# Decay exponents by constant selector weights from transposed sums, and the causal mask of four heads in one matmul

**Profile.** How to read it: one execution, slowest core, us unless ns; L and a number is a source line. 1 busy time by engine, 2 the same in 40 slices (tenths; PEclk the granted TensorE clock), 3 DMA queues, 4 the chain that set the end, 5 groups by cost and what they waited for, 6 DMA issues and landing times. The chain is left out here.

```text
span 1235.1 us, 30334 instructions; the slowest of 8 cores (1228.5 to 1235.1 us)
## 1 busy us (share of the span) xinstructions
PE 1087.5 (88%) x8103; PEld 646.4 (52%) x8103; DVE 886.0 (72%) x1719; ACT 843.1 (68%) x1864; POOL 414.9 (34%) x907
## 2 busy tenths in 40 slices
PE   3278879888999989998897889999999999989996
PEld 2156556566666666666664434444445444545542
DVE  2237788888887888888886449936993699369852
ACT  3178778787877777778786258846884688467731
POOL 4111434344333343443253048503640364023300
PEclk9979999999999999999999899999999999999998
DMA  9671192212212121122169869624002300221012
GB/s 163 121 101 35 40 175 80 84 60 91 74 49 83 53 96 69 53 79 75 57 128 176 160 150 160 98 69 137 1 1 85 120 1 2 86 78 35 2 46 86
DMA packets 55690, 100.66 MB, mean 82 GB/s; under 512 B 8065, under 2 KB 35641, under 8 KB 55412
## 3 DMA queue, kind: packets, MB, share of 16 engines
q0 software_dynamic: 20640, 30.07, 17.0%
q1 hardware_dynamic: 34166, 65.64, 16.4%
q10 hardware_dynamic: 718, 3.02, 0.9%
HBM read 104.09 MB, written 25.76 MB: 105 GB/s over the span
## 5 line engine op out<-in xcount | busy, mean ns | idle before, releaser
L2481 PE MATMUL ps<-hnA,WA 128*128 128x512 bf16 x1408 | 311.0, 381 | 6.3 <-DVE hnA L2246 4.0
L2239 DVE SCALAR_TENSOR_TENSOR A<-R,vecB,A 128x512 f32<-128x512 f32 x352 | 243.6, 747 | 35.4 <-ACT A L2385 28.1
L2481 PEld LDWEIGHTS ps<-hnA,WA 128*128 128x128 bf16 x1408 | 136.5, 98 | 170.0 <-issue 11.4
L1464 DVE SCALAR_TENSOR_TENSOR Acc<-Rst,vecA,Acc 128x256 f32<-128x256 f32 x384 | 171.7, 510 | 56.5 <-ACT Acc L1051 45.2
L490 PE MATMUL ps<-hnA,WA 128*128 128x256 bf16 x1280 | 173.7, 284 | 11.8 <-ACT Acc L1051 10.1
L2368 POOL COPY halo<-R 128x2 f32<-128x2 f32 x176 | 84.5, 480 | 281.0 <-ACT R L2384 274.9
L2294 PE MATMUL ps<-w_dn_sb,actT 128*128 128x512 bf16 x704 | 155.4, 379 | 1.8 <-DVE actT L2230 1.8
L490 PEld LDWEIGHTS ps<-hnA,WA 128*128 128x128 bf16 x1280 | 125.5, 101 | 40.7 <-issue 18.0
L2384 ACT ACTIVATE R<-ps 128x512 f32<-128x512 f32 x176 | 105.2, 598 | 54.5 <-PE ps L2481 41.6
L2385 ACT ACTIVATE A<-ps,vecB 128x512 f32<-128x512 f32 x176 | 136.1, 774 | 0.0
L1835 POOL COPY Rst<-halo 128x3 f32<-128x3 f32 x128 | 30.9, 243 | 292.7 <-DVE Acc L1464 277.2
(11 more groups left out here) (263 smaller groups left out, 1914.0 us busy)
## 6 DMA issues: line engine op xcount, KB each, us to landing
WA<-w_up POOLq DMA_DIRECT2D x10, 1024.0 KB, 23.0
xres<-x_p SPq DMA_DIRECT2D x16, 512.0 KB, 5.0
x2s<-xres SPq DMA_DIRECT2D x16, 512.0 KB, 2.9
WA<-x2s SPq DMA_DIRECT2D x16, 512.0 KB, 3.9
y_p<-WA SPq DMA_DIRECT2D x16, 512.0 KB, 3.3
xin<-x_p SPq DMA_DIRECT2D x14, 512.0 KB, 4.2
Hs<-st_ssm SPq DMA_DIRECT2D x48, 128.0 KB, 2.1
ssm_s<-Hs SPq DMA_DIRECT2D x48, 128.0 KB, 2.3
```

Source lines behind the costliest of these rows:

```text
L1464: e.scalar_tensor_tensor(Acc[n % 6], Rst[n % 4][:, k:k + T1], cw(k, CONV_ORDER[n % 16]), Acc[n % 6], ALU.mult, ALU.add).then_inc(*conv_dve ...
L2239: e.scalar_tensor_tensor(At(half, fc), Rt(half, fc)[:, k:k + T2], fw(k, cc), At(half, fc), ALU.mult, ALU.add).then_inc(*up_dve.did(t, fc, ...
L2481: m = e.matmul(ps[:, 2 * half + fc % 2, :].rearrange("p (a b) -> p a b", a=2), w_up_of(kc, cc), hnA[:, :, kc, :], start=kc == 0, stop=kc == 7)
```

**Old kernel.**

| what | value |
|---|---|
| time, median of 3 | 1238.13 us (1237.78 to 1239.1) |
| the profiled execution's own time | 1236.62 us |
| its span, slowest core | 1235.1 us (cores 1228.5 to 1235.1) |
| TensorE matmuls busy | 1087.5 us, 88% |
| TensorE weight loads busy | 646.4 us, 52% |
| VectorE busy | 886.0 us, 72% |
| ScalarE busy | 843.1 us, 68% |
| GpSimd busy | 414.9 us, 34% |

**Task.**

```python
acum = jnp.cumsum(dtc * a.reshape(G, R), axis=2)
diff = acum[:, :, :, None] - acum[:, :, None]
causal = jnp.tril(jnp.ones((Q, Q), dtype=bool))[:, :, None, None]
decay = jnp.exp(jnp.where(causal, diff, -jnp.inf))
cb = jnp.einsum('bclgn,bcsgn->bclsg', cc, bc)
mix = cb[..., None] * decay * dtc[:, :, None]
y_diag = jnp.einsum('bclsgr,bcsgrp->bclgrp', mix, xc)
decay_to_end = jnp.exp(acum[:, :, -1:] - acum)
chunk_states = jnp.einsum('bclgn,bclgr,bclgrp->bcgrpn', bc, decay_to_end * dtc, xc)
```

**Patch.** The cumulative sums are now also made transposed: dt*A is written four times side by side (at columns 0, 32, 64 and 96 of a row of 128, zeros between), and for each of the tile's two chunks one f32 matmul with it as weights and the triangle of ones as moving data gives the sums with heads on partitions, four copies of them. VectorE turns the copies at partitions 0, 64 and 96 into three bf16 parts (the rounded sum, the rounded rest, the rest of the rest). A constant 0/1 matrix `pick` holds, for each head, ones in the three rows of that head; broadcast along 128 columns it is the weight of one bf16 matmul per head. The mask is laid down first, for four heads at once, by one matmul of 512 columns. A group of four heads so has five matmuls in place of twelve. The two bf16 halves of dt*A and the bf16 triangle are gone.

```diff
@@ decay_mm @@
-                wait(e, dt_dve, t, "lo")
+                wait(e, dt_dve, t, "parts")
...
+            e.matmul(ps[:, 2 + k % 2, :].rearrange("p (h t) -> p h t", h=4), identb[:],
+                     bc(negtri[:].unsqueeze(1), [128, 4, 128]), start=True, stop=False, skip_group_check=True)
             for h in range(4 * k, 4 * k + 4):
-                A = ps[:, 2 + k % 2, (h % 4) * 128:(h % 4 + 1) * 128]
-                hj = j * H + h
-                e.matmul(A, bc(dtA16[t % 2][:, 0, hj:hj + 1], [128, 128]), tri16[:], start=True, stop=False)
-                e.matmul(A, bc(dtA16[t % 2][:, 1, hj:hj + 1], [128, 128]), tri16[:], start=False, stop=False)
-                m = e.matmul(A, identb[:], negtri[:], start=False, stop=True)
+                m = e.matmul(ps[:, 2 + k % 2, (h % 4) * 128:(h % 4 + 1) * 128], bc(pick[:, h:h + 1], [128, 128]),
+                             acumT[t % 2][:, j, :], start=False, stop=h % 4 == 3, skip_group_check=True)
             m.then_inc(*ssd_mm.did(c, "decay", k))
@@ small_mm, odd slots @@
-                e.matmul(ps[:, 7, 0:2 * H], tri[:], dtA[:])
-                e.matmul(ps[:, 7, 2 * H:4 * H], ones[:], dtA[:]).then_inc(*dt_mm.did(t, "acum"))
+                dtA = dtA4[:, :, 0, 0:H]
+                e.matmul(ps[:, 7, 0:2 * H].rearrange("p (j h) -> p j h", j=2), tri[:], dtA)
+                e.matmul(ps[:, 7, 2 * H:4 * H].rearrange("p (j h) -> p j h", j=2), ones[:], dtA)
+                for j in range(2):
+                    m = e.matmul(ps[:, 7, 128 + j * 128:256 + j * 128], dtA4[:, j].rearrange("p a h -> p (a h)"), tri[:])
+                m.then_inc(*dt_mm.did(t, "acum"))
@@ dt_split @@
-            e.tensor_tensor(dtA[:].rearrange("p (j h) -> p j h", j=2), dt_tok[t % 2][:].rearrange("p (j h) -> p j h", j=2),
-                            bc(a_bc[:].unsqueeze(1), [128, 2, H]), ALU.mult).then_inc(*dt_dve.did(t, "dtA"))
-            e.wait_ge(*dt_dve.after(t, "dtA"))
-            wait(e, ssd_mm, 2 * t - 3, "decay", 5)
-            e.tensor_copy(d16[:, 0, :], dtA[:]).then_inc(*dt_dve.did(t, "hi"))
-            e.wait_ge(*dt_dve.after(t, "hi"))
-            e.tensor_tensor(d16[:, 1, :], dtA[:], d16[:, 0, :], ALU.subtract).then_inc(*dt_dve.did(t, "lo"))
+            wait(e, const_dve, "dtA4")
+            for j in range(2):
+                m = e.tensor_tensor(dtA4[:, j, :, 0:H], bc(dt_tok[t % 2][:, j * H:(j + 1) * H].unsqueeze(1), [128, 4, H]),
+                                    bc(a_bc[:].unsqueeze(1), [128, 4, H]), ALU.mult)
+                m.then_inc(*dt_dve.did(t, "dtA") if j else dt_dve.did(t, "dtA", 0))
@@ dt_sums @@
-            e.tensor_copy(s[:, 0::2, :], ps[:, 7, 0:4 * H].rearrange("p (a h) -> p a h", a=2)).then_inc(*dt_dve.did(t, "acum"))
+            whole = ps[:, 7, 128:384].rearrange("p (j l) -> p j l", j=2)
+            part = acumT[t % 2]
+            wait(e, ssd_mm, 2 * t - 3, "decay", 5)
+            e.tensor_copy(part[:], whole).then_inc(*dt_dve.did(t, "first"))
+            e.tensor_copy(s[:, 0::2, :], ps[:, 7, 0:4 * H].rearrange("p (a h) -> p a h", a=2)).then_inc(*dt_dve.did(t, "sums"))
+            e.wait_ge(*dt_dve.after(t, "first"))
+            e.tensor_tensor(rest[64:128], whole[64:128], part[64:128], ALU.subtract).then_inc(*dt_dve.did(t, "acum"))
             e.wait_ge(*dt_dve.after(t, "acum"))
+            e.tensor_copy(part[64:128], rest[64:128]).then_inc(*dt_dve.did(t, "second"))
+            e.wait_ge(*dt_dve.after(t, "second"))
+            e.tensor_tensor(part[96:128], rest[96:128], part[96:128], ALU.subtract).then_inc(*dt_dve.did(t, "parts"))
@@ constants @@
-            e.tensor_copy(tri16[:], tri[:]).then_inc(*const_dve.did("tri16"))
+            e.memset(pick[:], 0.0).then_inc(*const_dve.did("pick0"))
+            e.memset(dtA4[:], 0.0).then_inc(*const_dve.did("dtA4"))
+            e.wait_ge(*const_dve.after("pick0"))
+            for a in (0, 64, 96):
+                e.tensor_copy(pick[a:a + 32, :], ident[a:a + 32, a:a + H]).then_inc(*const_dve.did(*(("pick",) if a == 96 else ("pick", a))))
```

More of the change, by code:

```diff
@@ L126, in build_pass @@
     negtri = sb(st, "negtri", [128, 128], BF16)
-    tri16 = sb(st, "tri16", [128, 128], BF16)
+    pick = sb(st, "pick", [128, H], BF16)
     vecA = sb(st, "vecA", [128, 112])
@@ L338, in build_pass @@
     nacum = [sb(pst, f"nacum{i}", [128, 2 * H]) for i in range(2)]
-    dtA = sb(pst, "dtA", [128, 2 * H])
-    dtA16 = [sb(pst, f"dtA16{i}", [128, 2, 2 * H], BF16) for i in range(2)]
+    dtA4 = sb(pst, "dtA4", [128, 2, 4, 32])
+    acumT = [sb(pst, f"acumT{i}", [128, 2, 128], BF16) for i in range(2)]
+    rest = sb(pst, "rest", [128, 2, 128])
     w2 = [sb(pst, f"w2{i}", [128, 2 * H]) for i in range(2)]
@@ L906, in _ @@
             e.wait_ge(*const_made.total())
-            e.wait_ge(*const_dve.after("tri16"))
+            e.wait_ge(*const_dve.after("pick"))
             for c in SLOTS:
@@ L1574, in dt_split @@
                 return
-            d16 = dtA16[t % 2]
             wait(e, dt_act, t, "ln")
             wait(e, dt_mm, t - 1, "acum")
-            e.tensor_tensor(dtA[:].rearrange("p (j h) -> p j h", j=2), dt_tok[t % 2][:].rearrange("p (j h) -> p j h", j=2),
-                            bc(a_bc[:].unsqueeze(1), [128, 2, H]), ALU.mult).then_inc(*dt_dve.did(t, "dtA"))
-            e.wait_ge(*dt_dve.after(t, "dtA"))
-            wait(e, ssd_mm, 2 * t - 3, "decay", 5)
-            e.tensor_copy(d16[:, 0, :], dtA[:]).then_inc(*dt_dve.did(t, "hi"))
-            e.wait_ge(*dt_dve.after(t, "hi"))
-            e.tensor_tensor(d16[:, 1, :], dtA[:], d16[:, 0, :], ALU.subtract).then_inc(*dt_dve.did(t, "lo"))
+            wait(e, const_dve, "dtA4")
[3 more added lines that the diff above has]
+                m.then_inc(*dt_dve.did(t, "dtA") if j else dt_dve.did(t, "dtA", 0))
         def dt_sums(e, c):
```

**Forecast.** The prediction took TensorE, the mixer's busiest engine, to bound the even slots, with TensorE waiting for VectorE in odd ones. Saving 11 us less some 4 us of VectorE's added work gave 7 us faster: 1231 us, range 1221 to 1240.

**Effect.** The edit cost 1.1% of the run time.

The kernel became slower: 1251.0 us (1250.88 to 1251.63) against 1238.1 us for the kernel before, a ratio of 1.0113 with a 95% interval of 1.0098 to 1.0128; the two medians by themselves give 1.0104. In some executions the cores of one die run at a lower granted clock throughout and take some per cent longer; no time, ratio or mean here includes them.

The account below looks back on a forecast made before the run.

Parts of the forecast that it names:

- TensorE's saving in the even slots: Mixer, even slots: the lighter decay groups' saving counted nearly whole, 8 x 1.37 = 11 us; little counted in odd slots.
- the work added to VectorE: Odd slots, sums: estimated 1.2 us more per tile, 10 us in all, of which some 4 us was taken off the gain.
- a group of four heads falls from 0.66 to 0.435 us: Mixer's decay groups on TensorE: 0.225 us less each, 21.6 us in all, 18 us net after two f32 matmuls per tile.
- The chain itself: Odd slots: convolution behind the sums, SiLU and first exponential, for which VectorE idles 1.79 us, all move later.
- strongest way to the other side: VectorE's chain ending odd slots paces both slots; no TensorE saving, most of 10 us shows: about 1244 us; slower had 0.15.

**Why the prediction was wrong.**

The prediction gave 1231 us, faster by 7: 11 us won by TensorE's saving in the even slots, less 4 us for the work added to VectorE. The kernel took 1251.0 us, slower by 1.1%.

**The main cause.** VectorE makes the three bf16 parts of the transposed sums with four more instructions per tile, and they stand ahead of its copies into Bz (they empty the PSUM bank into which TensorE next transposes the x of the coming tile), on the chain that sets the mixer's pace. TensorE's transposes wait for Bz, ScalarE's copy of x for the transposes, two SiLUs and a table load for that copy, and the exponential with which the next tile begins for them. From the last eviction (a copy out of PSUM) ahead of the Bz copies to these it was 1.29 us before and 2.95 after, and from the copies to that exponential 4.96 us before and after. So the 1.66 us by which the copies came later passed on whole, less about 0.1 us that the slot had gained ahead of them. Put into the kernel before alone, with TensorE's program as it was, those four instructions made it 1.0094 times as long (1.0073 to 1.0116); the whole change made it 1.0113 (1.0098 to 1.0128). With three of the four left out (the exponents then come from one bf16 part), and TensorE as after, it was 1.0027 (1.0014 to 1.0039).

**TensorE's saving was right in size and worth nothing.** The step was: a group of four heads falls from 0.66 to 0.435 us, 18 us less for TensorE in all. The trace after shows 0.44 us. (Six groups save 1.35 us by that and not the 1.37 that were multiplied, which changes nothing.) The step that failed came next: the saving of the even slots was counted nearly whole, 11 us, because TensorE was the busiest engine of the mixer, 480.6 of 540 us against VectorE's 444.7. It brought nothing. Part of the time went into longer waits of TensorE: on one core, between 200 and 700 us, that for VectorE's y1b grew from 5.0 to 8.1 us. The direct test is the kernel with one part of the sums in which the groups were filled up to twelve matmuls again, 22 us of added work for TensorE: it took 1.0004 times the time of before, where the same kernel with light groups took 1.0027.

**How busy TensorE was had been misread.** Matmuls in a row started 0.055 us apart but are counted at 0.22 us each, so their overlapped ends fill short idle times, and a share of 89% does not say that less work would be time won. The Trainium skill, in "Perfetto Trace Analysis", section "Identifying the Most-Contended Engine", calls the busy share of matmuls no good measure of how close TensorE is to its roofline, because matmuls are pipelined, and has its headroom judged by the share of the weight loads instead (or by the share of peak FLOPs). By that, TensorE's 334.5 of 540 us of weight loads (62%) stood behind VectorE's 444.7 (82%) in the kernel before, and the runs agree: work added to VectorE made the kernel slower, and work taken from TensorE did not make it faster.

**The cost of VectorE's work was sized too low, and then discounted.** The prediction put it at 1.2 us per tile, 10 us, of which 4 would show. As busy time that was right: VectorE's grew by 9.9 us. As a delay it was too little: the estimate took small operations at 0.2 us, and these four took 0.29 to 0.43 us each. The Bz copies came 1.66 us later, and a tile without the clock's fall at the turn from the even to the odd slot got 1.32 us longer with the whole change and 1.66 us with VectorE's work alone. The chain itself (the sums, the convolution, SiLU, the first exponential) had been named, with the 1.79 us that VectorE idles before the next tile's scales. That idle time is inside the loop of waits, as VectorE there waits for an exponential that its own earlier copies hold up. It is no slack for work ahead of those copies: on one core it was 1.31 us before and 1.31 after, with 1.66 us more work ahead of it. The prediction's strongest way to the other side was this loop, by which VectorE's chain sets the pace of both slots and most of its added work shows, for about 1244 us; slower had a chance of only 0.15. The loop was right, and the time still 7 us short.

**A second loss that was not in the sum: the clock.** At the turn from the even to the odd slot TensorE waits for ScalarE and VectorE. With lighter groups it idles longer there (about 1.95 us of the 4.6 us ahead of the turn, where it was 1.25), and its granted clock then fell to 0.50 in 32 of 48 tiles (six on each of the eight cores), where it had been 11. A tile with the fall was 1.24 us longer than one without (76.71 against 75.47), so the 21 more falls make 2.6 per core and about 3.3 us. In the kernel with one part of the sums, filling the groups up with useless matmuls took the falls from 35 to 3 of 48 tiles; the cores' mean span, held against the kernel before on the same chip, went from 4.0 to 1.9 us above it. The clock also fell at the end of the odd slot, in 25 of 48 tiles after the change and 11 before. With VectorE's work alone that was 27, with one part only or with the last two parts moved back none. So VectorE's added work, in that place, brought falls too; in the kernel with that work alone a tile with only such a fall took 75.9 to 76.0 us where others at the same place took 75.7.

**The sum.** For the six inner tiles, the second to the seventh: 6 x 1.32 = 7.9 us from VectorE's chain and 3.3 us from the clock, 11.2 against 10.7 measured. How the 10.7 us divide is not known better than roughly: most of the tiles behind the 1.32 us touch a fall at the end of an odd slot, and the only two tiles of the kernel after without any fall were 1.56 and 1.32 us longer than those at the same places before, which would make 8.6 us for the chain and leave 2.1 for the clock. The tile ahead of the six grew by 3.4 us, more than its share, and what follows the last tile's first exponential was 1.7 us shorter; these two were not followed up. The mean span of the cores grew by 12.5 us.

**What stays open.** VectorE's work alone gives as much in the mean span (13.0 us) as the whole change (12.5 us), although the change has the falls at the turn on top. In the six tiles it does not: it lost 8.2 us there and the whole change 10.7. Of its 13.0 us, 2.0 lie ahead of the first tile's exponential, where the whole change lost nothing, and that start differed by as much between other profiled executions. But its tile without the fall at the turn is 75.81 us against 75.47. The change also writes dt*A with two instructions where there were three, which starts the convolution behind it 0.36 us sooner; that this is the difference was argued from the timeline and not tried. Moving VectorE's last two instructions behind the convolution brought the Bz copies 0.78 us sooner and a tile without the fall at the turn from 75.47 to 74.57 us, but the kernel won only 4 to 5 us; TensorE's decay of the next tile then waited for the last part (10.4 us between 200 and 700 us on one core), which was not shown to be the reason. What decides in which tile the clock falls stays open too: within one kernel TensorE idled as long ahead of the turn in the tiles without the fall. So does a gain of 0.2% when the kernel before gets the mask of four heads in one matmul, with 1 fall at the turn.

**What to carry to other kernels.**

When engines hand work around in a loop, find the loop before you cost a change: line up one period of the trace from a fixed event, and see which engine's idle time ends on a wait that leads back to its own earlier work. Here work added there was paid in full, although the engine idles behind it, and work taken from an engine outside of it bought waits. The cheap test ahead of such a change is to add its cost alone to the old kernel; here that gave 1.0094 of the 1.0113.

**What the runs showed of the hardware.**

Less work for TensorE can cost time through its clock. With the decay groups at 0.44 us instead of 0.66, the granted clock was 0.50 for a stretch of 3.4 us (2.4 GHz halved to 1.2) after the waits at the turn in 35 of 48 tiles; with matmuls on zero weights filling the groups, in 3 of 48. Over the seven kernels it was 25, 32 and 35 of 48 with the light groups and 1, 3, 7 and 11 with the full ones. A fall at that place cost between 0.8 and 1.5 us by the medians of the kernels in which it was common, before and after among them.

A matmul of 512 columns took as long as four of 128: a group of one such matmul and eight of 128 columns took 0.66 us, as did a group of twelve of 128.
